# Two weight loads of a retention block moved ahead of the loop they were issued in, and one pair transposed on TensorE

## The edit

The query weights are requested in the fourth pass of the other half's loop, in one request. The branch weights are requested once, after that loop. The six requests in the own loop are gone. The first pair of the own half is transposed on PE, in the middle stretch, and modulated from PSUM; its two transposing transfers are gone. The transfers of the second pair name `wzb` among what they read, so SyncE waits for these weights before it issues them.

```diff
-        def f_dtp(pair):
+        def f_dtp(pair, after=()):
...
-                      f"tx{ch['n'] % 4}", reads=[ch["xs"][1]], writes=[f"xm{blk}_{j}"])
+                      f"tx{ch['n'] % 4}", reads=[ch["xs"][1]] + list(after), writes=[f"xm{blk}_{j}"])
...
         for p in range(8):
             pr = other[p]
             sq2(p + 2)
+            if p == 3:
+                wload("wq", wq, wq_d)
...
             scale2(p + 2)
-            if p == 7:
-                f_dtp(ownp[0])
             load2(p + 4)
...
         g_acc(other[7], range(4), 4, False, True)
+        wload("wzb", wzb, wzb_d)
...
         sq2(10)
-        f_aff(ownp[0], True)
+        f_tp(ownp[0])
+        f_aff(ownp[0])
         g_mm(7, 2)
...
-        f_dtp(ownp[1])
+        f_dtp(ownp[1], ["wzb"])
...
             sq2(9 + p + 2)
-            if p in (1, 2):
-                k0 = 4 * (p - 1)
-                P.dma("pool", lambda e, k0=k0: e.dma_start(out=wq[:, k0:k0 + 4, :], in_=wq_d[:, k0 * 512:(k0 + 4) * 512].rearrange("p (k c) -> p k c", k=4)),
-                      f"wq{k0}", writes=[f"wq{k0}"])
-            if p in (3, 4, 5, 6):
-                k0 = 2 * (p - 3)
-                P.dma("pool", lambda e, k0=k0: e.dma_start(out=wzb[:, k0:k0 + 2, :], in_=wzb_d[:, k0 * 1024:(k0 + 2) * 1024].rearrange("p (k c) -> p k c", k=2)),
-                      f"wzb{k0}", writes=[f"wzb{k0}"])
```

## The program it belongs to

```python
xm = rmsnorm(x, norm_w) * (1.0 + sc_x) + sh_x
h, bg, cg, za, q, k, v, zb, ga, gb = split(xm @ w_in)
q, k = rope2d(q), rope2d(k)
ret_x = bidir_retention(q, k, v, lg_f, lg_b, s_f, s_b)      # states s_f, s_b from the context tokens
conv_out = dwconv_centred(cg * h, conv_w, conv_b)
y_a = (silu(za) * bg * conv_out) @ w_a
y_b = (silu(zb) * groupnorm(ret_x)) @ w_b
x = x + g_x * ((sigmoid(ga) * y_a + sigmoid(gb) * y_b) @ w_out)
return rmsnorm(x, final_norm_w)
```

## The kernel as it stood

| what | value |
|---|---|
| time, median of 3 runs | 897.19 us (895.68 to 899.9) |
| the profiled execution | 893.57 us |
| its span on the slowest core (core 0) | 892.0 us |
| spans of the other cores | 887.2 to 891.7 us |
| busy share PE / VectorE / ScalarE / GpSimd | 89% / 51% / 40% / 36% |
| w_q: requests, KB each as listed (bf16 written), median to landing | 2, 512.0 KB, 10.8 us |
| w_zb: the same | 4, 512.0 KB, 8.2 us |

### One profiled run, no edit

The page is one execution under the profiler, slowest core; times in us unless marked ns, Lnnn a source line. Parts: engine busy times, 40 slices in busy tenths (PEclk is TensorE's granted clock), DMA queues, the critical chain, the costliest instruction groups (busy, mean ns, idle before and its releaser), DMA issues.

```text
span 892.0 us, 14050 instructions; the slowest of 8 cores (887.2 to 892.0 us)
## 1 busy us (share of the span) xinstructions
PE 798.3 (89%) x4399; PEld 385.5 (43%) x4480; DVE 454.6 (51%) x1058; ACT 360.7 (40%) x641; POOL 321.7 (36%) x344
## 2 busy tenths in 40 slices
PE   0179999989876998998989999999999999999996
PEld 0145445444443444444444444444444444444443
DVE  3458525889575766657524423443365511344336
ACT  3489656787455443443431221222122211122122
POOL 0136425666565444444410213212242233232333
PEclk9999999999897999999999999999999999999999
DMA  8997906999391222214440543345006070035133
GB/s 244 284 287 173 176 19 119 190 214 148 61 158 28 42 40 42 43 38 63 83 84 12 104 86 48 58 85 95 1 1 141 9 181 1 13 108 163 69 121 142
DMA packets 75999, 88.61 MB, mean 99 GB/s; under 512 B 54923, under 2 KB 61195, under 8 KB 74518
## 3 DMA queue, kind: packets, MB, share of 16 engines
q1 hardware_dynamic: 70022, 60.44, 26.5%
q0 software_dynamic: 5904, 27.27, 18.6%
HBM read 93.72 MB, written 8.39 MB: 114 GB/s over the span
## 4 chain that ended last, share of the span: by engine, by line
PE 75%; DMA 6%; DVE 5%; ACT 5%; issue 3%; POOL 2%; SPq 1%; DVEq 0%; POOLq 0%; ACTq 0%
PE P L1020 52%; PE P L583 12%; PE P L1284 6%; DMA kz<-x 6%; ACT tm L998 2%; DVE vb L1035 2%; PE P L701 2%; DVE cm L972 1%; ACT st L923 1%; SPq L478 1%; PE P L643 1%; PE P L964 1%; DVE tm L570 1%; PE P L965 1%; DMA vb<-tm 0%
## 5 line engine op out<-in xcount | busy, mean ns | idle before, releaser
L1020 PE MATMUL P<-xmt,vb 128*128 128x512 bf16 x1254 | 281.2, 379 | 4.0 <-DVE wt L1183 1.8
L1020 PEld LDWEIGHTS P<-xmt,vb 128*128 128x128 bf16 x1280 | 124.5, 98 | 152.6 <-issue 3.6
L583 PE MATMUL P<-wt,xmt 128*128 128x512 bf16 x667 | 160.2, 389 | 9.0 <-ACT xmt L504 4.8
L1020 PE MATMUL P<-xmt,wt 128*128 128x512 bf16 x494 | 115.9, 384 | 2.9 <-ACT tm L998 1.9
L1186 POOL TENSOR_TENSOR kz<-tm,wt 128x1024 bf16<-128x1024 f32 x16 | 45.7, 2856 | 161.3 <-DVE wt L1183 161.3
L583 PEld LDWEIGHTS P<-wt,xmt 128*128 128x128 bf16 x688 | 65.9, 100 | 85.5 <-issue 15.9
L1020 PEld LDWEIGHTS P<-xmt,wt 128*128 128x128 bf16 x512 | 50.0, 99 | 59.9 <-issue 5.4
L1263 DVE SCALAR_TENSOR_TENSOR tm<-tm,P 128x512 f32<-128x512 f32 x32 | 22.0, 688 | 87.2 <-PE P L1020 87.2
L1139 DVE TENSOR_TENSOR wt<-P,wt 128x512 f32<-128x512 f32 x32 | 22.1, 692 | 81.4 <-ACT wt L1138 60.0
L1020 PE MATMUL P<-vb,wt 128*128 128x512 bf16 x256 | 58.9, 381 | 5.3 <-DVE vb L1035 5.3
L1265 POOL TENSOR_TENSOR st<-st,tm 128x512 bf16<-128x512 bf16 x32 | 39.8, 1244 | 65.4 <-DVE tm L1263 65.4
(11 more groups left out here) (170 smaller groups left out, 1097.4 us busy)
## 6 DMA issues: line engine op xcount, KB each, us to landing
kz<-x SPq DMA_DIRECT2D x24, 512.0 KB, 7.2
wt<-x SPq DMA_DIRECT2D x24, 512.0 KB, 4.6
vb<-w_conv POOLq DMA_DIRECT2D x16, 512.0 KB, 9.3
out<-wt SPq DMA_DIRECT2D x15, 512.0 KB, 2.7
st<-ada_w SPq DMA_DIRECT2D x2, 2048.0 KB, 14.0
wt<-ada_w SPq DMA_DIRECT2D x2, 2048.0 KB, 28.9
vb<-w_mix POOLq DMA_DIRECT2D x8, 512.0 KB, 11.1
cm<-rope SPq DMA_DIRECT2D x33, 64.0 KB, 3.2
```

Source lines behind the costliest of these rows:

```text
L583: ins = e.matmul(pf(bank)[:, 0:wid], lhsT=lhs_x(ch, k), rhs=w[:, k, c0_:c0_ + wid], start=(k == 0), stop=(k == 7))
L1020: ins = e.matmul(pf(bank), lhsT=lhs(k), rhs=rhs(k), start=(k == 0), stop=(k == 7))
```

## Timing with the edit

Run time went down by 0.61%.

| | before | after |
|---|---|---|
| time, median of 20 runs each | 897.15 us | 891.68 us |
| ratio, 95% interval | | 0.9939 [0.9918, 0.996] |
| the profiled execution | 893.57 us | 890.43 us |
| its span, slowest core | 892.0 us | 888.9 us |
| middle stretch on PE, 8 cores | 30.2 to 30.4 us | 31.1 to 31.3 us |

A forecast was written before the change was run, and what follows sets the result against it. PE was taken to pace the own half's loop; 3.0 us of waits recovered less 1.06 us of transposes gave about 2 us, raised to 2.5 us for spared vector-engine backlog: 894.6 us, range 890.5 to 898.5.

The forecast's parts named there:

- the case given a chance of 0.62: Whole kernel: the time stays within 0.5% of the kernel before; chance 0.62.
- the one given 0.28: Whole kernel: the change makes it faster by over 0.5%; chance 0.28.
- The waits of PE would go: Own half's loop: of four PE waits, together 3.44 us on the profiled core, 2.5 to 3.4 us would go.
- The cost on PE: One added group of 16 transposes on PE, in a stretch without slack, costs 1.06 us.
- The mechanism: Own loop: weight transfers stretch transposing pairs from 2.60 to 6.07 us, delaying x loads; without them, nearly 2.6 us again.
- 3.0 less 1.06: Whole kernel: 3.0 us gained less 1.06 us for transposes, about 2 us; 2.5 us if vector engines' backlog is spared.
- The way to the other side: Head of own loop: slowed x loads and the branch-weight wait stall PE some 6 us, ending at 901 us; slower: 0.10.

## Looking back

### Why the prediction was right in its direction and range, and half the size

The main cause of the measured gain is that the six weight requests left the own half's loop. With them put back, and the first pair still transposed on PE, the own loop went from 97.2 to 100.2 us on average of the cores, and the kernel took 897.19 us, a ratio of 0.9997 [0.9955, 1.0039] to the kernel before. They had cost time in two ways, and either suffices to lose a large part of the gain:

- **Their place in GpSimd's order.** Each issue, 0.62 us, stood just ahead of GpSimd's scaling of the keys and pushed it beside VectorE's modulation of the next pair (the scale and shift of the transposed x). In the pass compared, the modulation took 3.37 us instead of 2.64, and PE waited 0.74 us for it. Requests at that place with nearly no bytes made the own loop 100.2 to 100.5 us on all eight cores, with one wait of PE in each of four passes; the same requests, after the state copy of the same pass, left it at 97.1 to 97.3 us. The full requests, moved in the same way within the pass, cut the mean of the own loop from 100.2 to 98.3 us.
- **Their bytes.** The full requests at this later place lengthened transposing transfers (to 6.3 us for a pair, from 2.6) and cost the own loop 0.1 to 2.1 us by core, 1.1 us on average, but the slowest core of a run about 4 us more than requests with nearly no bytes at that place.

The prediction, point by point:

- **Range and likeliest case.** 894.6 us was forecast, with a range of 890.5 to 898.5, as a change within 0.5%. Measured were 891.68 us and 0.61% faster, so the case given a chance of 0.62 did not come, but the one given 0.28. The range held the time; the gain was 5.5 us where 2.5 had been expected, and the interval of the ratio, 0.4 to 0.8% faster, leaves 2.5 us (0.3%) out.
- **The waits of PE would go.** Right, and fully: 3.44 us were counted on the profiled core, 2.5 to 3.4 of it expected back; the own loop of that core became 3.9 us shorter (101.16 to 97.23). The count had left out a fifth wait, of 0.47 us at 208.88.
- **The cost on PE.** Right: 1.06 us forecast for the 16 transposes, 0.9 us more in the middle stretch.
- **The mechanism.** Half right. It was said that slow transposing transfers delay the next load, and that this makes the evacuations late. The transfers did return from up to 6.8 us a pair to 2.6 (3.2 at most), but of the 3.1 us by which the own loop became shorter on average, 1.9 went when the full requests were moved within the pass, and 1.1 more when their bytes left too. To the place the prediction gave no price; it says only that GpSimd issues the same bytes in fewer requests. The trace of before had it: on seven of its eight cores the first PE wait of the own loop came at 171 to 173 us, was 0.73 or 0.74 us long and was for VectorE's modulation, too alike for a wait on transfers that had taken 3.1 to 5.3 us there for that pair. Only the eighth, the one that was read, had 1.02 us for ScalarE there.
- **The step that mis-sized the sum.** "3.0 less 1.06" was taken from one core of one execution. The profiled spans moved by 3.1 us, close to 3.9 less 0.9; the medians moved by 5.5. The profiled execution of before was 3.6 us faster than its kernel's median. The bytes in the own loop cost different cores in different runs, and the slowest of eight pays; this spread is no row of a single trace. That it accounts for all of the remaining 2.4 us is inferred and not shown. A part can be scatter between jobs: the kernel before had medians of 897.15, 894.83 and 893.52 us in three jobs, and the changed kernel was timed in the first alone.
- **The way to the other side.** The wait for the branch weights would hold the queue and cost 6 us. It did not bind: the weights landed at 122.3 us, the transfers went out at 135.3.
- **Not foreseen.** What the transposes on PE buy. The prediction counted them as a price only. With the first pair left to the DMA queue and the branch weights requested where they are now, the kernel took 921.8 to 948.9 us: a transposing transfer took up to 79.9 us beside the one large request.

What stays open is how the gain splits in the time of the slowest core. Against the kernel before of their own job, the requests with nearly no bytes changed the slowest core by -0.9 us at the old place and by -4.4 us at the later one, so that the place costs 3.5 us. With the full requests the same move is worth 0.7 us (+0.3 and -0.4), so that the two causes do not add up. By ratios to the kernel before, the place alone costs 0.26% (0.9972 to 0.9946) and the bytes alone 0.45% (0.9991 to 0.9946), both together 0.51% (0.9997 to 0.9946), but the first and the last are differences between runs on two chips, and each interval is 0.3 to 0.4% to either side.

### What to carry to other kernels

A DMA request on a computing engine is an instruction in that engine's order: put it where the engine waits anyway, and look at what the operation behind it will then run beside. Before large transfers are moved to a quiet stretch, look for transposing transfers that would be in flight with them. Where the metric is the slowest of many cores, contention costs more than the trace of one core in one run shows; compare the spans of all cores over many runs.

### What the runs showed of the hardware

VectorE's modulation (`tensor_scalar`, bf16 to bf16, 128x256, four operations) took 1.11 us beside no large GpSimd operation, 2.64 us with 2.16 us of them beside it, and 3.37 us with 2.89 us (overlaps added up from the rows of core 2, after and before: GpSimd's key scaling and state copy against the modulation's start and end). The added time is 0.7 to 0.8 of the overlap. The Trainium skill, page "SBUF — State Buffer", section "Who interferes with whom", says that a VectorE operation in a two-port mode, which `tensor_scalar` can enter, and a GpSimd operation exclude each other from a shared pair of ports for a whole instruction. The trace agrees in kind: the modulation is longer by 0.73 us with 0.73 us more of GpSimd's operations beside it. That it is this lock was not tested by itself.

One request of the branch weights (2048 KB written) in flight with two transposing transfers took 78.5 us to land on core 0, where it took 19.2 with none in flight, and the DMA engines moved 36 to 38 GB/s between 140 and 160 us, at a busy share above 1. The Trainium skill, page "DMA: Bandwidth & Descriptors", section "Rules for kernel authors", says that a transpose next to ordinary DMAs needs nothing. Its row is on data that two transposes can corrupt. The time is another matter, as the 78.5 us show, and there the measurement decides. Requests of a quarter of that size (512 KB written) beside transposing transfers in the own loop stretched a pair of them from 2.6 us to 6.8 us at most in the profiled execution of before, and to 8.8 us with the two query requests put back alone.
